# A two-layer decoder trunk: who scales and sums the conditioning chunks, and where the rotary angles are worked out

### What does this kernel compute?

```python
cond = silu(c)                                     # (1, 1024)
for l in range(2):
    mod = cond @ ada_w[l] + ada_b[l]               # (1, 6144), fp32
    sh1, sc1, g1, sh2, sc2, g2 = split(mod, 6)
    h = rmsnorm(x, norm1_g[l]) * (1 + sc1) + sh1
    x = x + g1 * hybrid_mixer(h, positions, ...)   # four attention branches, one of them with rotary keys
    h = rmsnorm(x, norm2_g[l]) * (1 + sc2) + sh2
    x = x + g2 * (swiglu(h) if l == 0 else moe(h))
return rmsnorm(x, final_norm_g)

ang = positions[..., None] * 10000 ** (-arange(16) / 16)
rope uses cos(ang), sin(ang)
```

### Which lines change?

GpSimd scales a half by four `tensor_scalar` operations of 256 columns each, with one value of `cond` per partition, in place of one `tensor_tensor` over 1,024 elements with `cond` broadcast. It also sums chunk 23, and `ada_direct` is gone. The positions are loaded first, with a semaphore of their own that they share with the constants; VectorE works out the angles before its first copies of x, and ScalarE takes the two sines after the first statistics.

```diff
@@ sync: loads at the start
-            sp.dma_start(const[:], a["consts"]).then_inc(start_loaded, 16)
+            sp.dma_start(cosT[64:96, :].bitcast(i32),
+                         a["positions"].broadcast_to([32, SEQ])).then_inc(angles_loaded, 16)
+            sp.dma_start(const[:], a["consts"]).then_inc(angles_loaded, 16)
             sp.dma_start(htmp[:]..., a["x"]...).then_inc(start_loaded, 16)
-            sp.dma_start(cosT[64:96, :].bitcast(i32),
-                         a["positions"].broadcast_to([32, SEQ])).then_inc(start_loaded, 16)
@@ tensor
-            pe.wait_ge(start_loaded, 48)
+            pe.wait_ge(angles_loaded, 32)
+            pe.wait_ge(start_loaded, 16)
...
-                def ada_direct(acc, n, i):
-...
                     elif name[:4] == "adar":
                         acc = wait_acc_free(pe, name, l)
-                        by_pool = range(3 if name == "adar3" else 4)
-                        if name == "adar3":
-                            pe.wait_ge(ada_summed, l * ADA_HALVES + 2 * ADA_ORDER.index(LAST_ADA))
-                            ada_direct(acc, 3, LAST_ADA)
-                        else:
-                            pe.wait_ge(ada_summed, l * ADA_HALVES + 8 * (int(name[4:]) + 1))
+                        by_pool = range(4)
+                        pe.wait_ge(ada_summed, l * ADA_HALVES + 8 * (int(name[4:]) + 1))
@@ scalar
                 if l < 1:
                     std("stats1")
+                    act.wait_ge(rope_arg, 1)
+                    A(sinT[64:96, :], sinT[64:96, :], ACT.Sin).then_inc(rope_ready, 1)
+                    A(cosT[64:96, :], cosT[64:96, :], ACT.Sin, bias=C["half_pi"][64:96, :], scale=-1.0) \
+                        .then_inc(rope_ready, 1)
                     split_high(act, SPLITS[0], l)
...
                         unit(name)
-                        if name == "ik" and l < 1:
-                            act.wait_ge(rope_arg, 1)
-                            A(sinT[64:96, :], sinT[64:96, :], ACT.Sin).then_inc(rope_ready, 1)
-                            A(cosT[64:96, :], cosT[64:96, :], ACT.Sin, bias=C["half_pi"][64:96, :], scale=-1.0) \
-                                .then_inc(rope_ready, 1)
@@ vector (the same operations stood in rope_angles, called after "ik" in layer 0)
             R = slice(64, 96)
+            dve.wait_ge(angles_loaded, 32)
+            step(dve.tensor_copy(sinT[R, :], cosT[R, :].bitcast(i32)))
+            step(TS(sinT[R, :], sinT[R, :], C["inv"][R, :], None, ALU.mult))
+            step(TS(tmpA[R, 0:256], sinT[R, :], 1.0 / (2 * math.pi), 12582912.0, ALU.mult, ALU.add))
+            step(TS(tmpA[R, 0:256], tmpA[R, 0:256], 12582912.0, None, ALU.subtract))
+            c1 = 6.28125
+            c2 = math.floor((2 * math.pi - c1) * 2 ** 21) / 2 ** 21
+            for c in (c1, c2, 2 * math.pi - c1 - c2):
+                step(STT(sinT[R, :], tmpA[R, 0:256], -c, sinT[R, :], ALU.mult, ALU.add))
+            step(TS(sinT[R, :], sinT[R, :], -3.1415925, 3.1415925, ALU.max, ALU.min))
+            STT(cosT[R, :], sinT[R, :], -1.0, sinT[R, :], ALU.mult, ALU.max).then_inc(rope_arg, 1)
             for b in (1, 3):
                 dve.wait_ge(x_turned, b + 1)
@@ gpsimd, sum_ada
-                    step(pool.tensor_tensor(w, w, cond[:, 4 * half:4 * half + 4].unsqueeze(2)
-                                            .broadcast_to([P, 4, COLS]), ALU.mult))
+                    for k in range(4):
+                        ins = pool.tensor_scalar(w[:, k, :], w[:, k, :], cond[:, 4 * half + k:4 * half + k + 1], None,
+                                                 ALU.mult)
+                    step(ins)
                     step(pool.tensor_tensor(w[:, 0:2, :], w[:, 0:2, :], w[:, 2:4, :], ALU.add))
@@ gpsimd, mixer_ada
                     for half in range(2):
-                        if i != LAST_ADA:
-                            sum_ada(i, half, ada_sum[:, i % 8, :], l)
+                        sum_ada(i, half, ada_sum[:, i % 8, :], l)
```

More of the change, by code:

```diff
@@ L114 @@
 ADA_HALVES = 2 * len(ADA_ORDER)
-LAST_ADA = 23
 EARLY = tuple(range(8, 16))
@@ L252, in trunk @@
         start_loaded = sem("start_loaded")
+        angles_loaded = sem("angles_loaded")
         rows_cleared = sem("rows_cleared")
@@ L2039, in _ @@
                 advance("iq")
[L2040 to L2052, removed]
                 for name in PRE[PRE.index("iq"):]:
@@ L2066, in _ @@
                         unit(name)
-                        if name == "ik" and l < 1:
-                            rope_angles()
                 for t in range(NATT + 2):
```

### Where does the old version spend its time?

The page is one execution under the profiler, slowest core; times in us unless marked ns, Lnnn a source line. Parts: engine busy times, 40 slices in busy tenths (PEclk is TensorE's granted clock), DMA queues, the critical chain, the costliest instruction groups (busy, mean ns, idle before and its releaser), DMA issues.

```text
span 1826.9 us, 26043 instructions
## 1 busy us (share of the span) xinstructions
PE 1726.4 (94%) x10124; PEld 1493.1 (82%) x10124; DVE 1543.0 (84%) x1314; ACT 1137.6 (62%) x1150; POOL 506.1 (28%) x367
## 2 busy tenths in 40 slices
PE   6799999999999999999899999999999999999997
PEld 5778888989999879888788778887788877888775
DVE  6868995798988769967799989999999999999995
ACT  3454443344443564434588887788887888878873
POOL 0884880268887507832000000000000000000000
PEclk7889988999999999899999999999999999999999
DMA  9544553557765635543599999999999999999992
GB/s 331 189 159 153 195 185 127 166 181 258 257 237 182 203 117 165 173 170 94 208 390 397 397 397 398 371 397 397 396 397 373 397 396 398 397 367 398 397 397 93
DMA packets 252702, 516.09 MB, mean 282 GB/s; under 512 B 16082, under 2 KB 103196, under 8 KB 238236
## 3 DMA queue, kind: packets, MB, share of 16 engines
q1 hardware_dynamic: 240582, 472.10, 70.8%
q0 software_dynamic: 11520, 41.95, 6.5%
q10 hardware_dynamic: 470, 0.31, 0.1%
HBM read 513.00 MB, written 1.05 MB: 281 GB/s over the span
## 4 chain that ended last, share of the span: by engine, by line
PE 60%; DVE 20%; DMA 10%; issue 5%; ACT 3%; SPq 1%; POOL 0%; DVEq 0%; ACTq 0%
PE ps L727 42%; DMA raw_more<-in_moe_w 7%; DVE elo L2180 6%; DVE slo L414 5%; PE ps L719 3%; PE ps L720 3%; DMA raw<-in_moe_w 2%; PE ps L1223 2%; PE ps L733 1%; PE ps L1021 1%; DMA gates<-in_ada_w 1%; PE ps L1205 1%; ACT ehi L1639 1%; DVE pd L1970 1%; PE ps L1281 1%
## 5 line engine op out<-in xcount | busy, mean ns | idle before, releaser
L2180 DVE TENSOR_TENSOR elo<-raw_more,ehi 128x2048 fp32r<-128x2048 f32 x192 | 432.3, 2287 | 6.7 <-ACT ehi L1639 4.5
L1639 ACT CAST ehi<-raw_more 128x2048 fp32r<-128x2048 f32 x192 | 365.7, 1914 | 81.7 <-DMA raw_more<-in_moe_w 47.9
L414 DVE TENSOR_TENSOR slo<-raw,shi 128x1024 fp32r<-128x1024 f32 (+1 forms) x210 | 376.5, 1835 | 46.3 <-ACT shi L405 45.9
L727 PE MATMUL ps<-hh,shi 128*128 128x256 f32 x1264 | 369.8, 293 | 26.5 <-DVE slo L414 22.3
L727 PE MATMUL ps<-hl,shi 128*128 128x256 f32 x1264 | 360.7, 285 | 0.0
L727 PE MATMUL ps<-hh,slo 128*128 128x256 f32 x1264 | 360.2, 285 | 0.0
L2180 DVE TENSOR_TENSOR elo<-raw,ehi 128x2048 fp32r<-128x2048 f32 x144 | 325.1, 2287 | 12.0 <-PE ps L727 4.7
L1639 ACT CAST ehi<-raw 128x2048 fp32r<-128x2048 f32 x144 | 273.8, 1909 | 55.3 <-DMA raw<-in_moe_w 34.2
L727 PEld LDWEIGHTS ps<-hh,shi 128*128 128x128 f32 x1264 | 246.6, 195 | 40.6 <-issue 22.9
L405 ACT CAST shi<-raw 128x1024 fp32r<-128x1024 f32 (+1 forms) x210 | 207.0, 1023 | 110.9 <-PE ps L727 93.9
L727 PEld LDWEIGHTS ps<-hl,shi 128*128 128x128 f32 x1264 | 246.5, 195 | 0.4
(11 more groups left out here) (345 smaller groups left out, 2980.9 us busy)
## 6 DMA issues: line engine op xcount, KB each, us to landing
raw_more<-in_moe_w SPq DMA_DIRECT2D x192, 1024.0 KB, 12.6
raw<-in_moe_w SPq DMA_DIRECT2D x144, 1024.0 KB, 12.6
raw<-in_w_in SPq DMA_DIRECT2D x50, 1024.0 KB, 5.2
ada_raw<-in_ada_w POOLq DMA_DIRECT2D x80, 512.0 KB, 4.4
raw<-in_ffn_w SPq DMA_DIRECT2D x33, 1024.0 KB, 5.4
raw<-in_w_branch SPq DMA_DIRECT2D x8, 1024.0 KB, 5.0
raw<-in_w_out SPq DMA_DIRECT2D x8, 1024.0 KB, 5.2
raw<-in_ada_w SPq DMA_DIRECT2D x4, 1024.0 KB, 10.2
```

The lines of the kernel that those rows point to most:

```text
L414: dve.tensor_tensor(slo[:, u, 0:n], raw[:, slot, half * n:(half + 1) * n], shi[:, u, 0:n].bitcast(f32), ALU.subtract).then_inc(split_full[ ...
L727: ins = mm(outp, lhs, rhs, start=first and n == 0, stop=last and n == 2, skip_group_check=True)
L1639: act.copy(ehi[:, n % EHI, :], raw_at(n % ERAW)).then_inc(e_hi, 1)
L2180: TT(elo[:, n % ELO, :], raw_at(n % ERAW), ehi[:, n % EHI, :].bitcast(f32), ALU.subtract) \
```

### How long did it take before?

| | |
|---|---|
| time, median of 3 runs | 1826.41 us (1821.78 to 1827.72) |
| the profiled execution, its own time | 1828.87 us |
| its span in the profile | 1826.9 us |
| mean granted TensorE clock | 0.969 |
| TensorE busy | 1726.4 us (94%) |
| VectorE busy | 1543.0 us (84%) |
| ScalarE busy | 1137.6 us (62%) |
| GpSimd busy | 506.1 us (28%) |

### What did the forecast say?

The prediction took VectorE's rotary chain at the start of layer 0 and GpSimd's sum of chunk 23 in each layer as the places that matter: 1826.4 - 9.5 - 1.6 = 1815.3 us, range 1805 to 1832.

### Did it help?

The edit cost 4.7% of the run time.

The changed kernel took 1910.81 us (median of 4 runs, 1906.27 to 1916.78) against 1825.74 us (median of 4 runs of the kernel before), a ratio of 1.0474 with a 95% interval of 1.0456 to 1.0492: 85 us slower. The profiled execution took 1911.22 us, its span is 1909.2 us, the mean granted TensorE clock 0.95.

The account below looks back on a forecast made before the run.

Parts of the forecast that it names:

- The price of the scaling: GpSimd's four one-input operations per half: between 0.94 and 2.9 us, taken as 1.6, saving 0.3 us per half.
- the gain per layer: GpSimd's sums of chunk 23 ready at about 282.7 us, against TensorE through at 283.59: 0.8 us per layer.
- Contention, the rival that was named: Short GpSimd operations wait for VectorE's memory port: 0.5 us more per half, 1841 us; chance of any slower result 0.20.
- The prediction's sum: Both terms over the whole kernel: 1826.4 - 9.5 for rotary operations - 1.6 for chunk 23 in both layers = 1815.3 us.
- Chunk 23: Modulation sum, once per layer: at the old pace ready 4 us late; with cheaper scaling 1.6 us gained in both.
- The rotary angles: Start of layer 0: VectorE's nine operations move into idle time, priced at zero; TensorE goes on earlier, -9.5 us.

### Why was the prediction wrong?

The main cause: scaling a half (512 rows of one chunk of 256 columns) by four one-input `tensor_scalar` operations with a value per partition takes GpSimd much longer than the one two-input product did, and GpSimd's sums had little slack. The least time of a half's scaling went from 1.88 to 3.65 us and the mean from 1.95 to 4.72 us. GpSimd became the engine that sets the pace of both mixers: TensorE waited 110.6 us for its sums, where it had waited for none. With only the single product put back in the changed kernel, it took 1834.0 us instead of 1910.8. With four operations kept but made two-input, it took 1841.4.

The form of the operation and the number of operations can't be given shares of the loss, as they work together. Up to the end of TensorE's last sums in layer 1 the kernels with chunk 23 on GpSimd do the same work, and there the traces stand at 806.9 us with one two-input product, 811.5 with four, 825.2 with one one-input operation and 883.0 with four. The number alone adds 5 us, the form alone 18, both 76. These are single executions, and runs of one kernel lie up to 20 us apart (1818.8 to 1838.6 us for the kernel before), so the 5 and the 18 are rough; that most of the loss needs both is clear of that spread.

**The price of the scaling, the step that failed.** The prediction bounded four one-input operations over 256 elements above by four two-input adds, 4 x 0.73 = 2.9 us, and took 1.6 us. They took 3.6 us with TensorE, VectorE and ScalarE idle, and 4.7 in the mean. The bound rested on the assumption that one input can't be dearer than two. No row of the kernel before had such an operation on GpSimd, and with no row of the form the bound was a guess. (By its own figures the gain per layer was 283.6 - 282.7 = 0.9 us and not 0.8, which changes nothing.) The Trainium skill's GPSIMD Engine Reference (3.1, "Elementwise", and the table of 4.1) gives about 1.8 cycles of a 1.2 GHz clock for each element at best and 2.6 for a two-input operation, and calls one-input work roughly line-rate. By that, an estimate for four operations over 256 elements is 4 x 256 x 1.8 / 1.2 GHz = 1.5 us, near what was forecast. The traces disagree for the one-input form: 3.6 us, and (2842 - 912) / 768 = 2.5 ns per element, against (1.26 - 0.72) us / 256 = 2.1 ns for an add, near the 2.2 ns of 2.6 cycles, and (1882 - 602) / 768 = 1.7 ns for a product with a broadcast second input. The measurement decides. Why the form is slow, and whether a constant in place of the value per partition would be fast, was not tried.

**Contention, the rival that was named.** The prediction's way to a slower kernel was that each short operation waits for a VectorE operation that holds the same port, 0.5 us per half, 1841 us in all. The lengthening is there. The four took 3.62 us with the others idle and up to 7.46 us beside them, in the mean 4.72, so about 1.1 us per half, of which the following add gave back 0.5 (1.39 us in the mean instead of 1.85). Four two-input operations have as many turns at the port; they took 2.41 us at the least and 2.93 in the mean, 0.5 us more, and the kernel 1841 us. So of the 1.8 us between the two means, 1.2 are the least time of the form and 0.55 its longer delays: contention is the smaller part. VectorE gained, but not by the number of operations. Its low-part operations took 1879 ns in the mean in the kernel with one two-input product for a half and 1788 with four; with one one-input operation they took 1437 and with four 1358. Why the one-input form held VectorE up less is not shown. In the changed kernel TensorE reached the first group at 154.9 us instead of 174.3, 19.4 us earlier, of which the rotary angles account for 8.6. That head start was worth nothing, as TensorE then waited at the second group. The Trainium skill's SBUF — State Buffer ("Who interferes with whom") says that a VectorE instruction with two SBUF inputs contends with a GpSimd instruction that reads SBUF, and that the later one blocks; the 3.62 us that became 7.46 beside VectorE agree with it.

**Slack.** The prediction's sum charged a slower half only to the 16 halves between TensorE's first group and its last in each layer. With the measured halves, 8.45 us in layer 0 (198.0 to 333.3 us) and 8.74 in layer 1 (739.4 to 879.3), that sum has GpSimd ready 28 and 33 us after TensorE's direct products had ended before: 1826.4 - 9.5 + 61 = 1878 us. So the right price, with all else in the sum as it was, makes the kernel 51 us slower, and 33 us are left. The 16 halves of the first two groups of layer 0 hold most of these. Before, GpSimd had done them at 152.4 us and waited 22.5 us for TensorE; in layer 1, whose first two groups are summed during the feed-forward part of layer 0, it waited 67.6. Now those of layer 0 ended at 196.6 us, 41.6 us after TensorE had come for the first group and 8.0 after it had come for the second. The next half began at 198.0 us, where with the early angles alone it began at 167.7: 30 us for which the sum had no term. All 32 halves of layer 0 stood in one row, from 47.3 to 333.3 us, 8.9 us each, against the 7.05 before. This is why the loss is not in proportion to the scaling time: with a mean of 1.96, 2.93, 3.05 and 4.72 us (one product, four products, one and four one-input operations) TensorE waited 15.8, 36.5, 49.4 and 110.6 us for GpSimd, and with the rotary part alone not at all.

**Chunk 23.** At the old pace the prediction had the sums ready 4 us after TensorE's direct products ended, in each layer, 8 us. In the trace with chunk 23 on GpSimd, the single product and the early angles, TensorE waited 8.1 and 7.7 us and was spared the direct products of 4.2 and 3.5 us: 8.2 us. By the medians, 1834.0 against 1822.7 us with the early angles alone, it is 11.4 us. The mechanism was right and the size near. One part that was left out is TensorE's clock in layer 1. Behind the wait the 16 sums took 3.55 us at a granted clock of 0.50, the lower of the two levels, where 12 had taken 1.34 at 1.00; in layer 0 the clock was at 0.50 there in both kernels. In the changed kernel this reached further: the granted clock was 0.71 from 180 to 263 us and 0.73 from 263 to 337, where the kernel before had 0.94 from 176 to 286. What that cost by itself was not separated.

**The rotary angles.** Predicted -9.5 us. In the traces TensorE comes to the first group of layer 0 8.6 us earlier, as the operations found idle time of VectorE (3.4 us in place of 8.8), and the lead is still there at the end of the mixer of layer 1 (788.2 against 800.4 us). Over the whole kernel the medians show -3.0 us with an interval from -9.5 to +1.1 us. So the mechanism is seen in the trace, and its worth at the end is not settled.

The steps, as differences of medians: -3.0 us for the angles, +11.4 for chunk 23, +7.3 for four two-input operations in place of one, +69.4 for making these four one-input. They add up to the whole because each starts where the one before ended; in another order the last two would come out otherwise, as the 18 and 58 us of the traces with one one-input operation between them show.

### What carries over to other kernels?

A form of operation that no row of the profile shows has no price, and "one input is cheaper than two" is no bound on GpSimd: measure one such operation, idle neighbours beside it, before it goes into a loop of 80. For an engine off the chain, write down by how much it is early at each meeting point (here 22.5 us before TensorE's first group and about 4.5 us before the last); in this kernel a change that ate this cost little up to there and much behind it. Two changes that each fit into the slack can together overrun it, so what one of them cost is known only beside the other. And when an experiment changes values, see first whether anything in the program depends on them: a router did here, and the run could be read only up to it.

### What did the runs show of the hardware?

On GpSimd, fp32, 128 partitions, least times: `tensor_scalar` with a value per partition 0.91 us for 256 elements and 2.84 for 1,024; `tensor_tensor` with a broadcast second input 0.60 and 1.88; a plain add 0.72 for 256 and 1.26 for 512. VectorE's two-input subtractions over 1,024 elements (a few over 512) took 1.88 us in the mean in the kernel with one two-input GpSimd product for a half, 1.79 with four, 1.44 with one one-input operation and 1.36 with four. VectorE's nine rotary operations on 32 partitions by 256 took 3.4 us with GpSimd idle and 8.8 us with GpSimd at work. In the 29 us in which TensorE had nothing to do its granted clock was 0.50, the lower level, 1.2 GHz.
